# Square sums as a tree, logits taken from x, rotary halves swapped by transfers, and a new order around the first dense weights and the tables

**Profile.** One profiled execution on the slowest core, in us unless ns is written; L12 is line 12 of the kernel. 1 busy time (PEld: TensorE's weight loads), 2 busy tenths in 40 slices (PEclk: granted clock), 3 DMA queues, 4 the chain that ended last, 5 costly groups with the idle time before them and its releaser, 6 DMA issues.

```text
span 3231.3 us, 57487 instructions
## 1 busy us (share of the span) xinstructions
PE 3051.9 (94%) x22604; PEld 2836.1 (88%) x22604; DVE 2069.9 (64%) x2865; ACT 1542.1 (48%) x2092; POOL 77.6 (2%) x92
## 2 busy tenths in 40 slices
PE   6989999986999999999799999999997899999998
PEld 6978888875999877777689999999997899999998
DVE  4766666665355688888567766776675555555544
ACT  4444444433343477777544544444453444444443
POOL 0000000001000000000100000000001000000000
PEclk9999999998999999999899999999998999999999
DMA  5423333311566799999344444444442455555554
GB/s 193 146 93 116 114 120 116 113 53 46 155 180 183 217 345 333 351 329 369 129 130 140 155 134 137 147 144 134 141 157 79 150 181 177 181 179 182 178 183 137
DMA packets 231239, 545.03 MB, mean 169 GB/s; under 512 B 16768, under 2 KB 98944, under 8 KB 231040
## 3 DMA queue, kind: packets, MB, share of 16 engines
q1 hardware_dynamic: 229664, 537.99, 51.0%
q0 software_dynamic: 656, 2.49, 0.3%
q10 hardware_dynamic: 720, 1.74, 0.1%
HBM read 540.05 MB, written 2.10 MB: 168 GB/s over the span
## 4 chain that ended last, share of the span: by engine, by line
PE 64%; issue 26%; DVE 7%; ACT 3%; POOL 0%; DMA 0%; DVEq 0%; ACTq 0%; POOLq 0%; SPq 0%
PE gp L451 18%; PE gp L452 17%; PE gp L453 17%; PE pm L512 3%; PE pm L500 2%; DVE arena L1833 2%; DVE w_lo L1652 1%; ACT w_hi L1139 1%; PE pm L490 1%; DVE arena L1671 0%; POOL arena L390 0%; PE pm L1054 0%; PE pm L478 0%; PE pm L1065 0%; DVE x L1796 0%
## 5 line engine op out<-in xcount | busy, mean ns | idle before, releaser
L1652 DVE TENSOR_TENSOR w_lo<-stage,w_hi 128x1024 fp32r<-128x1024 f32 x1018 | 1237.6, 1223 | 709.7 <-ACT w_hi L1139 694.9
L1139 ACT ACTIVATE w_hi<-stage 128x1024 fp32r<-128x1024 f32 x1018 | 1073.2, 1057 | 819.3 <-PE gp L453 612.3
L451 PE MATMUL gp<-h_both,w_hi 128*128 128x256 f32 x4432 | 1295.7, 292 | 45.4 <-DVE h_both L1664 14.3
L452 PE MATMUL gp<-h_both,w_hi 128*128 128x256 f32 x4432 | 1258.6, 284 | 0.0
L453 PE MATMUL gp<-h_both,w_lo 128*128 128x256 f32 x4432 | 1257.8, 284 | 0.0
L451 PEld LDWEIGHTS gp<-h_both,w_hi 128*128 128x128 f32 x4432 | 854.5, 193 | 65.0 <-issue 21.5
L452 PEld LDWEIGHTS gp<-h_both,w_hi 128*128 128x128 f32 x4432 | 855.3, 193 | 2.5 <-issue 1.7
L453 PEld LDWEIGHTS gp<-h_both,w_lo 128*128 128x128 f32 x4432 | 854.3, 193 | 0.0
L451 PE MATMUL gp<-y_both,w_hi 128*128 128x256 f32 x978 | 286.3, 293 | 18.3 <-issue 7.3
L452 PE MATMUL gp<-y_both,w_hi 128*128 128x256 f32 x978 | 280.7, 287 | 0.0
L453 PE MATMUL gp<-y_both,w_lo 128*128 128x256 f32 x978 | 280.5, 287 | 0.0
(11 more groups left out here) (482 smaller groups left out, 3516.4 us busy)
## 6 DMA issues: line engine op xcount, KB each, us to landing
stage<-in_stream SPq DMA_DIRECT2D x1018, 512.0 KB, 4.3
x<-in_x SPq DMA_DIRECT2D x4, 512.0 KB, 8.7
out<-arena SPq DMA_DIRECT2D x4, 512.0 KB, 2.6
arena<-in_lora POOLq DMA_DIRECT2D x8, 192.0 KB, 3.0
c<-in_c POOLq DMA_DIRECT2D x1, 896.0 KB, 5.0
c<-in_c ACTq DMA_DIRECT2D x1, 704.0 KB, 10.4
c<-in_c ACTq DMA_DIRECT2D x1, 640.0 KB, 7.9
vecs<-in_vecs ACTq DMA_DIRECT2D x1, 184.0 KB, 5.5
```

The costliest lines, as they stand in the source:

```text
L451: T.matmul(o, w_hi[:, slot, w], hi[:, k, :], start=first[t], stop=False)
L452: T.matmul(o, w_hi[:, slot, w], lo[:, k, :], start=False, stop=False)
L1139: A.activation(w_hi[:, slot, :], stage[:, k, :], ACT.Copy).then_inc(s_hi, 1)
L1652: V.tensor_tensor(w_lo[:, slot, :], stage[:, sub % SLOTS, :], w_hi[:, slot, :].bitcast(F32), ALU.subtract).then_inc(s_lo, 1)
```

**Timings so far.**

| | before |
|---|---|
| median of 3 runs (lowest to highest) | 3232.96 us (3228.83 to 3234.07) |
| profiled execution, its own time | 3232.96 us |
| its span | 3231.3 us |
| TensorE matmul busy | 3051.9 us (94%) |
| VectorE busy | 2069.9 us (64%) |
| ScalarE busy | 1542.1 us (48%) |
| GpSimd busy | 77.6 us (2%) |
| lora weights by GpSimd's queue, issue to landing | 3.0 us |

**Reference program.**

```python
def rms_norm(x, g, eps=NORM_EPS):
    xf = x.astype(jnp.float32)
    y = xf * lax.rsqrt(jnp.mean(xf * xf, axis=-1, keepdims=True) + eps)
    return (y * g.astype(jnp.float32)).astype(x.dtype)

    x1, x2 = xf[..., :half], xf[..., half:]          # rope
    out = jnp.concatenate([x1 * cos - x2 * sin, x2 * cos + x1 * sin], axis=-1)

    grp_prob = jax.nn.softmax((t @ w_route_group).astype(f32) + b_route_group.astype(f32), axis=-1)   # t = normed x
    exp_logits = ((t @ w_route_expert).astype(f32) + b_route_expert.astype(f32))
    for e in range(N_EXPERTS):
        he = jax.nn.silu(t @ w_e_gate[e]) * (t @ w_e_up[e])
        y = y + combine[:, e:e + 1] * (he @ w_e_down[e]).astype(f32)
```

**Patch.** The square sums: GpSimd adds fewer blocks for the second and third norm, VectorE adds pairs of blocks, and TensorE sums what is left. The logits are matmuls of x with the router weights, which are multiplied by the gain once, and the root is multiplied in when they are read. The rotary halves are swapped by two transfers per turn, issued from GpSimd, and the sign moves into the table of sines. Four of the eight groups of token-row transposes, and the end of the routing, move behind the first splits of the dense expert's weights. The tables are loaded on the queue that loads x and the first weights, behind them.

```diff
-        SUMMED = [8, 12, 12, 12, 15]
+        SUMMED = [8, 8, 5, 12, 15]
+        PE_SUMS = [[(8, 1)], [(8, 2), (12, 3)], [(5, 0), (6, 0), (7, 0), (8, 4)], [(12, 5)], [(15, 0)]]
...
+            for o, src in ((c12[:, 0:N1], c1_in), (c0[:, :], c0_in), (route[:, :, :], route_in), (rbias[:, :], rbias_in)):
+                sp.dma_start(o, src).then_inc(s_load, 16)
...
+            def swapped(o, i_, half):
+
+                for k in range(2):
+                    pool.dma_start(o[k * half:(k + 1) * half], i_[(1 - k) * half:(2 - k) * half]).then_inc(sem("s_at_rot"), 16)
...
+                pool.wait_ge(sem("s_rw_mR"), 2 * p + 2)
+                pool.wait_ge(sem("s_ds_qn"), p + 1)
+                swapped(d_t2, d_qn, 64)
...
+                pool.wait_ge(s_evac[0], EV_T2[0] + 11 * i + 4)
+                pool.wait_ge(s_inv, 9 * (i + RWKV_P) + 9)
+                swapped(w_t2, w_raw, 16)
...
-                for k in range(SUMMED[n], KT):
-                    pe.wait_ge(sem("s_sq"), KT * n + k + 1)
-                    ins = T.matmul(pm[:, 4, 0:S], ones[:, :], hf[:, k, :], start=False, stop=k == KT - 1)
+                for at, (k, merges) in enumerate(PE_SUMS[n]):
+                    if merges:
+                        pe.wait_ge(sem("s_merged"), merges)
+                    else:
+                        pe.wait_ge(sem("s_sq"), KT * n + k + 1)
...
-                    pe.wait_ge(sem("s_ds_qn"), i + 1)
                     pe.wait_ge(sem("s_rw_tok"), i + 1)
-                    T.matmul(pm[:, 3, :], con("perm_q"), d_qn.rearrange("p a b -> p (a b)"), start=True,
-                             stop=True).then_inc(sem("s_at_rot"), 1)
...
+            def logits(q):
+
+                pe.wait_ge(s_evac[1], EV_T1[1] + 4 * (RWKV_P - 1) + max(q + 1, 2))
+                for kt in range(4 * q, 4 * q + 4):
+                    ins = T.matmul(pm[0:20, 1, 0:S], route[:, kt, :], x[:, kt, :], start=kt == 0, stop=kt == KT - 1)
+                return ins
+
+            pe.wait_ge(sem("s_rt_w"), 1)
+            logits(0)
+            logits(1)
             norm_sum(1)
-
-
-            for kt in range(KT):
-                if kt % 4 == 0:
-                    pe.wait_ge(sem("s_hf"), 4 + kt // 4 + 1)
-                ins = T.matmul(pm[0:20, 1, 0:S], route[:, kt, :], hf[:, kt, :], start=kt == 0, stop=kt == KT - 1)
-            ins.then_inc(s_rt_pe, 1)
+            logits(2)
+            logits(3).then_inc(s_rt_pe, 1)
             htok_bank = [gp[:, 0, :], gp[:, 1, :], gp[:, 2, :], pm[:, 4, :], pm[:, 0, :], pm[:, 3, :], pm[:, 0, :], pm[:, 3, :]]
 
             def token_rows(b):
+                pe.wait_ge(sem("s_hf"), 4 + b % 4 + 1)
                 if b >= 6:
                     pe.wait_ge(s_rt_ac, RT_AC[f"rows{b - 2}"])
                 for k in range(4):
                     ins = T.transpose(htok_bank[b][:, k * P:(k + 1) * P], hf[:, 4 * (b % 4) + k, (b // 4) * P:(b // 4 + 1) * P], ident)
                 ins.then_inc(s_rt_pe, 1)
 
-            token_rows(0)
-            token_rows(1)
-            pe.wait_ge(s_rt_ac, RT_AC["logits"])
+            pe.wait_ge(sem("s_rt_lg"), 1)
             for tt in range(NT):
                 ins = T.transpose(pm[:, 2, 32 * tt:32 * tt + 20], lgs[:, tt * P:(tt + 1) * P], ident[0:20, 0:20])
             ins.then_inc(s_rt_pe, 1)
-            token_rows(2)
+            token_rows(0)
             pe.wait_ge(s_rt_dv, RT_DV["oneh"])
             T.matmul(pm[:, 1, 0:4], ones[:, :], oneh[:, 0, :], start=True, stop=False)
             T.matmul(pm[:, 1, 0:4], ones[:, :], oneh[:, 1, :], start=False, stop=True).then_inc(s_rt_pe, 1)
             T.matmul(pm[:, 2, 64:68], con("incl"), oneh[:, 0, :], start=True, stop=True)
             T.matmul(pm[:, 2, 68:72], con("incl"), oneh[:, 1, :], start=True, stop=False)
             T.matmul(pm[:, 2, 68:72], ones[:, :], oneh[:, 0, :], start=False, stop=True).then_inc(s_rt_pe, 1)
-            for b in range(3, 8):
+            for b in range(1, 4):
                 token_rows(b)
...
+            def column(u, o, first=False):
 
                 for hf_ in range(2):
+                    if first:
+                        pe.wait_ge(sem("s_hlo"), 4 + 2 * hf_ + 2)
...
+                    if (kind, e) == ("G", 0) and n < 2:
+                        token_rows(4 + 2 * n)
+                        token_rows(5 + 2 * n)
...
-                for n in range(2):
-                    ins = T.matmul(pm[:, n, :], con("perm_w"), w_raw[:, 2 * n:2 * n + 2, :].rearrange("p a b -> p (a b)"),
-                                   start=True, stop=True)
-                ins.then_inc(sem("s_at_rot"), 1)
...
-            for o, src in ((c0[:, :], c0_in), (c12[:, 0:N1], c1_in),
-                           (route[:, :, :], route_in), (rbias[:, :], rbias_in)):
-                act.dma_start(o, src).then_inc(s_load, 16)
...
-            for sub in range(RING):
-                split(sub)
-            norm(0)
+            split(0)
+            split(1)
+            norm(0, mid=lambda: split(2))
             act.wait_ge(sem("s_vecs"), 16)
...
-            for q in range(3):
+            high(0)
+            token_rows(0)
+            for q in range(1, 4):
                 high(q)
-            act.wait_ge(s_rt_pe, RT_PE["logits"])
-            A.activation(lgs, pm[0:20, 1, 0:S], ACT.Copy).then_inc(s_rt_ac, 1)
-            high(3)
-            for b in range(4):
-                token_rows(b)
+                token_rows(q)
             act.wait_ge(s_rt_dv, RT_DV["group_exp"])
             A.activation(e4, g4, ACT.Exp).then_inc(s_rt_ac, 1)
             act.wait_ge(s_rt_dv, RT_DV["expert_exp"])
             A.activation(w16e[:, :, 0:4], es, ACT.Exp).then_inc(s_rt_ac, 1)
-            for b in range(4, 8):
-                token_rows(b)
             for sub in range(RING):
                 split(2 * U_MOE + sub)
...
+            def merge(n, ready, a, b, m):
+
+                dve.wait_ge(sem("s_sq"), KT * n + ready)
+                return V.tensor_tensor(hf[:, a:a + m, :], hf[:, a:a + m, :], hf[:, b:b + m, :], ALU.add)
...
-            for sub in range(RING):
-                split(sub)
+            link(merge(0, 12, 8, 10, 2))
+            link(merge(0, 16, 12, 14, 2))
+            link(merge(0, 16, 8, 12, 2))
+            merge(0, 16, 8, 9, 1).then_inc(sem("s_merged"), 1)
+            split(0)
+            split(1)
...
-            norm(0, VEC["g_mix"])
+            norm(0, VEC["g_mix"], mid=lambda: split(2))
...
-                    dve.wait_ge(sem("s_at_rot"), i + 1)
-                    link(V.tensor_tensor(d_t2, pm[:, 3, :].rearrange("p (a b) -> p a b", a=2), bc(con("sin_q"), 2), ALU.mult))
+                    dve.wait_ge(sem("s_at_rot"), 32 * (i + 1))
+                    link(V.tensor_tensor(d_t2, d_t2, bc(con("sin_q"), 2), ALU.mult))
...
+            V.tensor_tensor(route[:, :, :], route[:, :, :], vecs[:, VEC["g_ffn"]:VEC["g_ffn"] + KT].unsqueeze(2).broadcast_to([P, KT, 20]),
+                            ALU.mult).then_inc(sem("s_rt_w"), 1)
...
+            fold1(RWKV_P, 3)
+            link(merge(1, 12, 8, 10, 2))
+            merge(1, 12, 8, 9, 1).then_inc(sem("s_merged"), 1)
+            dve.wait_ge(s_sub, T1_AT[RWKV_P, "W", 3] + 1)
+            for b in range(2):
+                xs = x[:, 12 + 2 * b:14 + 2 * b, :]
+                V.tensor_tensor(xs, xs, gp[:, 1 + b, :].rearrange("p (a c) -> p a c", a=2),
+                                ALU.add).then_inc((sem("s_half_x"), s_evac[1])[b], 1)
+            merge(1, 14, 12, 13, 1)
+            link(merge(1, 16, 14, 15, 1))
+            merge(1, 16, 12, 14, 1).then_inc(sem("s_merged"), 1)
...
+            scaled(0, 4)
+            dve.wait_ge(s_rt_pe, RT_PE["logits"])
+            V.tensor_tensor(lgs, pm[0:20, 1, 0:S], n_rs[0:20, :], ALU.mult).then_inc(sem("s_rt_lg"), 1)
+            scaled(4, 6)
...
+            scaled(8, 12)
+            lowered(0)
+            lowered(1)
+            scaled(12, 16)
+            split(2 * U_MOE)
+            lowered(2)
+            lowered(3)
+            split(2 * U_MOE + 1)
+            split(2 * U_MOE + 2)
...
+            link(merge(2, 12, 8, 10, 2))
+            link(merge(2, 16, 12, 14, 2))
+            link(merge(2, 16, 8, 12, 2))
+            merge(2, 16, 8, 9, 1).then_inc(sem("s_merged"), 1)
...
-                dve.wait_ge(sem("s_at_rot"), DSA_H + i + 1)
-                V.tensor_tensor(w_t1, w_raw, bc(con("cos_w"), 4), ALU.mult)
-                link(V.tensor_tensor(w_t2, pm[:, 0:2, :].rearrange("p n (a b) -> p (n a) b", a=2), bc(con("sin_w"), 4), ALU.mult))
-                V.tensor_tensor(w_qk, w_t1, w_t2, ALU.add).then_inc(sem("s_at_qk"), 1)
+                dve.wait_ge(s_y, Y_T2 + 2 * i + 1)
+                dve.wait_ge(sem("s_at_rot"), 32 * (DSA_H + i + 1))
+                V.tensor_tensor(w_qk, w_raw, bc(con("cos_w"), 4), ALU.mult)
+                link(V.tensor_tensor(w_t2[0:32], w_t2[0:32], bc(con("sin_w"), 4)[0:32], ALU.mult))
...
+            link(merge(3, 16, 12, 14, 2))
```

(106 more changed lines are left out.)

**Predicted.** TensorE sets the time, busy for 3051.9 of 3231.3 us, so savings count in its own work or where it waits. Terms 11 + 5 + 4 + 6 + 1 + 3 = 30 us give 3203 us, range 3190 to 3219.

**Outcome.** The kernel now needs 0.73% less time.

| | before | after |
|---|---|---|
| median of the runs (us) | 3231.37 (3228.83 to 3234.07, 4 runs) | 3211.60 (3209.96 to 3213.79, 4 runs) |
| the profiled execution's time, and its span (us) | 3232.96, 3231.3 | 3209.96, 3208.1 |

After stands to before as 0.9927 (95% interval 0.9911 to 0.9942): 0.7% faster, 19.8 us by the medians and 23.2 us by the two spans. The forecast was 30 us.

The account below looks back on a forecast made before the run.

Parts of the forecast that it names:

- 16 permutation matmuls forecast at 11 us: Second loop's rotary: removing 16 matmuls costing 13.6 us saves 11 us, allowing for fill work that now ends earlier.
- VectorE's lost wait of 16.1 us: Rotary: VectorE also loses a wait of 16.1 us for the permutation matmuls.
- The slower way: Both loops: GpSimd's transfers land after VectorE needs them, 4 us in each of 16 turns, near 3265 us; chance slower 0.05.
- The first loop's 5 us: First loop's rotary: removing 8 permutation matmuls costing 6.8 us saves 5 us.
- the same 0.85 us a matmul: Rotary in both loops: each permutation matmul costs 0.85 us, from two records of 0.59 us with some overlap.
- The start's 4 us: First norm: root some 5 us sooner; a weight split between the norm's halves takes 1.2 us, so 4 us remain.
- 3 us forecast: Routing: logits some 6 us earlier; first dense weights' split and sixteen transposes moved into TensorE's stream leave 3 us.
- the fourth scaled quarter: Routing: the split of the first dense weights still stands behind this quarter, limiting the gain to 3 us.
- The third norm's 6 us: Third norm: TensorE sat 8.06 us behind GpSimd's sums; five sums there and a VectorE tree save about 6 us.
- The fourth norm's 1 us: Fourth norm: the changed square sums give 1 us.

**Why the prediction was right in its direction and too large in its sum.**

The forecast was 3203 us, 30 us less (range 3190 to 3219); measured were 3211.60 us, 19.8 us less.

**The main cause of the gain is the second loop, and there the forecast held.** With 16 permutation matmuls forecast at 11 us, the loop gave 12.8 us in the trace: its turns went from 111.3 to 109.6 us. Putting the matmuls back, unread, cost 12.2 us (3223.77 against 3211.60 us) and brought the turns back to 111.30 us although VectorE did not wait for them; the transfers alone on the old kernel took it to 3218.15 us, a ratio of 0.9966 (0.9952 to 0.9981). TensorE is the pacer there, so what leaves its stream leaves the time. VectorE's lost wait of 16.1 us, which the prediction also named, was worth nothing.

**The slower way didn't come about.** Transfers that land too late in each of 16 turns would have cost 64 us. They landed 2.3 and 2.5 us after issue at the median, and VectorE showed no wait for them in either loop.

**The first loop's 5 us was the wrong step.** The prediction carried the same 0.85 us a matmul over to a loop where the matmul stood in front of a wait. Turns 2 to 7 took 77.00 us in both kernels, and 77.00 us again with the matmul put back in the first seven. In each turn a chain of solver levels goes back and forth between TensorE and VectorE, and the freed time became TensorE's wait for VectorE: in this loop its idle time before one group of the solver's matmuls rose from 6.2 to 11.2 us, and fell to 6.7 us with seven of the matmuls put back. A busy share of 94% over the span says nothing of such a place; even within one of these turns TensorE was busy for 73.95 of 77.00 us.

**The start's 4 us was won and then lost with more besides.** The first products did come 4.3 us sooner, with 2 records in the sum of squares where 16 stood (the prediction called the 16 matmuls; they are two records each of 8). The first loop began only 2.3 us sooner than in the first trace of the kernel before, and 1.1 us sooner than in its second. In the first loop's last turn, which has no weight products from 714 to 748 us in the trace of before, the granted clock fell to 0.50 (1.2 GHz) at about 734 us instead of 746, and the turn lost 6.3 us. With the start's part of the change alone the kernel took 3239.06 us against 3231.99, ratio 1.0015 (1.0003 to 1.0028): by itself this part is a loss. The matmul taken from that turn is not the reason, since putting it back left the fall at about 736 us and the time at 3209.65 us. The prediction priced every stage at the clock that the trace of before shows there, and so had no term for this. The page "TensorE: Matmul & The Clock Gate" of the Trainium skill, Part 1, section "What's actually happening", says that the activity window behind the clock is free-running and doesn't restart with the kernel, so that the moment of a change varies. The traces agree in so far as the moment varied by about 2 us within the three with the old start (745 to 746 us) and within the five with the new (734 to 737 us). What sets the two groups some 8 us apart isn't shown. It isn't how early the turn was reached: the unchanged kernel traced again reached it 1.2 us sooner than in its first trace and fell at 745 us, and the start alone reached it 0.8 us sooner and fell at about 736 us. Nor does the new start bring the loss each time: one of ten executions with the start alone took 3230.24 us, and six of 31 of the kernel before took 3237.5 us or more. Why the new start brings the early fall stays open.

**The routing was mis-sized: 3 us forecast, about 8.5 us measured** from the end of the last turn to the first dense group. The order was written 7.3 us earlier although the loop before it ended 4.1 us later. The first dense product followed the order by 10.5 us before and 11.0 us after, so the order's gain went through to the dense weights almost whole, where the prediction held most of it back behind the fourth scaled quarter. The lead was 6.8 us at the first dense product and 4.4 us at the end of the group: the transposes that moved into TensorE's stream stand in between, in two blocks that delay the products by 0.8 us each, and the clock stayed at 0.50 for 6.1 us behind the first product instead of 4.6 us. What of these 8.5 us belongs to the logits from x and what to the moved transposes was not run apart, nor what to the clock, which stood at 0.81 over the logits before (783 to 792 us) and at 1.00 after (775 to 785 us).

**The third norm's 6 us** came in as 5.9 us: TensorE's wait for GpSimd went from 8.06 to 2.62 us, the eight records in front of it took 0.7 us less at a granted clock of 1.00 instead of 0.55, which is luck, and the sum behind it, ten records in both, took 4.6 us instead of 4.3. The 1.3 us more up to the second loop can't be credited to the change, as the second trace of the kernel before gained as much there. **The fourth norm's 1 us** was 2.5 us with the output. **The experts, with no term in the sum, lost 3.6 us.** About 2.5 us of that lie in two dips of the clock, at about 1080 and 1280 us, that the first trace of before lacks. Its second trace has one, at about 1428 us, and lost 1.3 us over the experts with nothing changed; but all four traces of kernels with the whole change have two such dips there, and the four others one or none. So whether the dips belong to the execution or to the change stays open.

In sum: -2.3 (start, up to the end of the first turn), +6.3 (last turn), -8.5 (routing), +3.6 (experts), -5.9 and -1.3 (third norm and after it), -12.8 (second loop) and -2.5 (end) make -23.4 us, for 23.2 us between the spans, the rest being rounding.

**What to carry to other kernels.**

Before a matmul saved is counted, ask of its place in each loop whether TensorE's work or a chain through another engine ends last there: the sign is TensorE's idle time just before the chain's next matmuls, and there a cheaper TensorE only waits longer. Microseconds won early can be lost again in a later stretch whose granted clock falls, as here in the turn whose solver has no weight products beside it, so compare such a stretch's windows, with their clock, before crediting or blaming the work inside it. Trace the unchanged kernel twice: what its own two traces differ by in a stage, here up to 1.3 us, is no gain of the change. Where several parts are changed at once, time each part alone: here one part gave half of the gain or more, and another, with the same good local reading, was a loss by itself.

**What the runs showed of the hardware that was not expected.**

The granted clock sat at 0.50 (1.2 GHz) from about 734 to past 750 us while TensorE's records covered 7.09 and 6.32 of 8 us, so the fall can't be read from the busy time. In the stretch ahead of it, from 726 to 734 us, TensorE was busy for 4.61 us at full clock in the kernel that fell and for 4.51 us in the one that did not yet fall.

The time of one and the same kernel follows its mean granted clock: 18 runs of the kernel before went from 3227.94 us at 0.984 to 3240.94 us at 0.978, and those of the kernel after from 3209.96 us at 0.983 to 3213.79 us at 0.980. A change of a few microseconds can only be read beside that number.

A VectorE operation on 32 partitions took as long as on 128 (1207 and 1220 ns for 1024 elements each), and two swapping transfers cost GpSimd 1.03 to 1.05 us of issue and land 2.3 to 2.5 us after issue at the median.
